# A macaron FFN and mLSTM layer on eight cores: another order of the mixer's tile, quartered x loads, TensorE sums for the last squares, and the state's copy on ScalarE

## The diff under test

The mixer's tile has another order of its projections: four `qk` instead of six now stand in the tail of the tile before, the others are spread over the start of the tile, and the `g` projections stand in pairs between the recurrence's steps. The pooling's levels become single events. The state's bf16 copy moves from VectorE to ScalarE. In the FFN stages x is loaded in quarters, and norm stores, norm loads, final scalings and background conversions stand at other places of the list. In the last pair of tiles the squares of the output norm are summed by TensorE (`sqp`) and the root is taken by ScalarE (`rootact`).

```diff
     def colsum(f, p, b, what, a):
-        later(1, "rsstore", f, p, b, what)
-        later(2, "rsload", f, p, b, what)
+        later(3, "rsstore", f, p, b, what)
+        later(7, "rsload", f, p, b, what)
...
-            later(3, "hT4", f, p, d)
+            later(8 if d < ND - 1 else 3, "hT4", f, p, d)
-                later(5, colsum, f, p - 1, 1, "out", 1)
+                later(9, colsum, f, p - 1, 1, "out", 1)
                 for k in range(KC):
-                    later(8 + 3 * k, "fin", f, p - 1, 0, k)
-                    later(30 + 3 * k, "fin", f, p - 1, 1, k)
-                later(42, "residual", f, p)
+                    later(9 + 3 * k, "fin", f, p - 1, 0, k)
+                    later(34 + 3 * k, "fin", f, p - 1, 1, k)
+                for q in range(4):
+                    later(44 + 4 * q, "residual", f, p, q)
...
-                xload(f, p + 1, 0, "slot")
+                for q in range(4):
+                    later(1 + 5 * q, "xload", f, p + 1, 0, ("slot", q))
             if d == 6 and (f or p) and not last:
-                norm_in(f, p + 1, 0, 3, 3)
+                norm_in(f, p + 1, 0, 5, 3)
-            if f == 0 and 1 <= p < NP - 1 and d % 2 == 0:
+            if f == 0 and 1 <= p < NP - 1 and d >= 7:
                 bg_next()
...
+            if P == 4 and f == 1 and last:
+                for n, k in enumerate(range(4, 8)):
+                    later(1 + n // 2, "sqp", f, p, 0, "out", k, asum, False, k == 7)
+                later(3, "rootact", f, p, 0, "out", asum, False)
+                bsum = o.bank(4 + ybank % 3)
+                last_sum.append(bsum)
+                for n, k in enumerate(range(4, 8)):
+                    later(3 + n // 3, "sqp", f, p, 1, "out", k, bsum, n == 0, False)
+                for k in range(KC):
+                    later(4 + k // 4, "fin", f, p, 0, k)
...
-    for n in range(12):
+    for n in range(3):
         o.step()
-    colsum(1, NP - 1, 1, "out", 1)
-    for _ in range(3):
-        o.step()
-    for k in range(KC):
-        ev("fin", 1, NP - 1, 0, k)
+    for k in range(4):
+        ev("sqp", 1, NP - 1, 1, "out", k, last_sum[0], False, k == 3)
+    ev("rootact", 1, NP - 1, 1, "out", last_sum[0], False)
     for k in range(KC):
         ev("fin", 1, NP - 1, 1, k)
...
     def conv(i, ch, r):
         ev("conv", i, ch, r)
-        later(1, "qsilu", i, ch)
+        later(2 if ch < 7 else 1, "qsilu", i, ch)
...
     def pool(i, g):
-        ev("pool", i, g)
-        later(3 + (g > 1), "yb", i, g)
+        ev("poolhalo", i, g)
+        for lv in range(g + 1):
+            later(lv, "pool", i, g, lv) if lv else ev("pool", i, g, 0)
+        later(3 + g, "yb", i, g)
...
-        run((qk, i, 6), (u, i, 0), (qk, i, 7), (oo, i, 0), (u, i, 1), (oo, i, 1), (v, i, 0), (oo, i, 2))
+        G2 = lambda: (gl.pop(0), gl.pop(0))
+        run((qk, i, 4), (u, i, 0), (oo, i, 0), (qk, i, 5), (u, i, 1), (oo, i, 1), (qk, i, 6), (oo, i, 2), (v, i, 0), (qk, i, 7),
+            (u, i, 2), (v, i, 1), (oo, i, 3))
         ev("weigh", i, 0)
-        run((SK, i, 0), (v, i, 1), (v, i, 2), (A, i, 0), (u, i, 2), (v, i, 3), (SK, i, 1), (oo, i, 3), gl.pop(0), (TT, i, 0))
-        run((A, i, 1), gl.pop(0), gl.pop(0), (SK, i, 2), (u, i, 3), gl.pop(0), (TT, i, 1))
-        run((A, i, 2), gl.pop(0), gl.pop(0), (SK, i, 3), gl.pop(0), gl.pop(0), (TT, i, 2))
-        run((A, i, 3), gl.pop(0), gl.pop(0), gl.pop(0), gl.pop(0), gl.pop(0))
+        run((SK, i, 0), (v, i, 2), (v, i, 3), (A, i, 0), (u, i, 3), gl.pop(0), (SK, i, 1), *G2(), (TT, i, 0))
+        run((A, i, 1), *G2(), (SK, i, 2), *G2(), (TT, i, 1))
+        run((A, i, 2), *G2(), (SK, i, 3), *G2(), (TT, i, 2))
+        run((A, i, 3), *G2(), gl.pop(0))
         ev("xsload", i, 2)
         ev("xsload", i, 3)
-        run((TT, i, 3), gl.pop(0), gl.pop(0), gl.pop(0))
+        run(gl.pop(0), (TT, i, 3), gl.pop(0))
...
-            run((gates, n), (qk, n, 0), (out, i, 0), (qk, n, 1), (out, i, 1), (gs, n), (out, i, 2), (qk, n, 2), (out, i, 3), (gm, n),
-                (out, i, 4), (qk, n, 3), (out, i, 5), (gend, n), (out, i, 6), (qk, n, 4), (out, i, 7), (qk, n, 5))
+            run((gates, n), (qk, n, 0), (out, i, 0), (out, i, 1), (gs, n), (qk, n, 1), (out, i, 2), (out, i, 3), (gm, n),
+                (qk, n, 2), (out, i, 4), (out, i, 5), (gend, n), (qk, n, 3), (out, i, 6), (out, i, 7))
...
+                elif kind == "decay":        # ScalarE's program
+                    i, c = a
+                    w.wait_ge(*has("gates", i))
+                    w.wait_ge(*own())
+                    w.wait_ge(*has("mem"))
+                    w.wait_ge(*has("Cf", *((i, c - 1) if c else (i - 1, 3))))
+                    w.wait_ge(*has("Aread", *((i, c - 1) if c else (i - 1, 3))))
+                    for hd in range(H):
+                        q = e.activation(Cbf[:, hd, :], Cf[:, hd, :], AF.Copy, scale=sm[:, i % 2, DEC, c, hd:hd + 1])
+                    q.then_inc(*done("a_state", ("Cbf", i, c)))
...
-                elif kind == "decay":        # VectorE's program
-                    for hd in range(H):
-                        q = e.tensor_single_scalar(Cbf[:, hd, :], Cf[:, hd, :], sm[:, i % 2, DEC, c, hd:hd + 1], ALU.mult)
-                    q.then_inc(*done("v_state", ("Cbf", i, c)))
```

More of the change, by code:

```diff
@@ L93, in work_order @@
     nunit = {"n": 0, "loaded": 0}
+    last_sum = []
     units = []
@@ L129, in colsum, with rootact @@
         ev("colsum", f, p, b, what, a, bk)
-        later(1, "rsstore", f, p, b, what)
-        later(2, "rsload", f, p, b, what)
-    def rootact(f, p, b, bk=None):
-        ev("rootact", f, p, b, bk or o.bank(7), bk is None)
+        later(3, "rsstore", f, p, b, what)
+        later(7, "rsload", f, p, b, what)
+    def rootact(f, p, b, what):
+        ev("rootact", f, p, b, what, o.bank(7), True)
     def apply_in(f, p, b, step, per):
@@ L234, in ffn @@
             if P == 2:
-                norm_out(f, p, 0, range(0, 4), 1, 1)
-                ev("xpart", f, p, 0, 0)
+                if f == 1 and last:
+                    asum = o.bank(7)
+                    for k in range(4):
+                        later(1 + k, "sqp", f, p, 0, "out", k, asum, k == 0, False)
+                else:
+                    norm_out(f, p, 0, range(0, 4), 1, 1)
+                later(3, "xpart", f, p, 0, 0)
                 if not last:
-                    xload(f, p + 1, 1, "temp")
+                    for q in range(4):
+                        later(q // 2 + 1, "xload", f, p + 1, 1, ("temp", q)) if q > 1 else ev("xload", f, p + 1, 1, ("temp", q))
                     for k in range(KC):
                         later(5 + k // 2, "sq", f, p + 1, 1, "in", k, 0)
-                    later(10, rootact, f, p + 1, 1)
+                    later(10, rootact, f, p + 1, 1, "in")
                     apply_in(f, p + 1, 1, 12, 2)
                     combos(f, p + 1, 16)
-            if P == 4:
+            if P == 4 and f == 1 and last:
[8 more added lines that the diff above has]
+                    later(4 + k // 4, "fin", f, p, 0, k)
+            elif P == 4:
                 norm_out(f, p, 0, range(4, 8), 1, 1)
@@ L247, in ffn @@
                 later(1, "xpart", f, p, 0, 4)
-                for k in range(4):
-                    later(7 + k, "sq", f, p, 1, "out", 4 + k, 1)
+                if f == 0 or not last:
+                    for k in range(4):
+                        later(7 + 2 * k, "sq", f, p, 1, "out", 4 + k, 1)
                 later(3, "xpart", f, p, 1, 4)
             if P == 3:
-                for k in range(4):
-                    later(7 + k, "sq", f, p, 1, "out", k, 1)
+                if f == 0 or not last:
+                    for k in range(4):
+                        later(11 + 2 * k, "sq", f, p, 1, "out", k, 1)
                 later(1, "xpart", f, p, 1, 0)
@@ L290, in work_order @@
         for k in range(KC):
-            ev("sqp", 0, 0, b, k, roots[b])
-        rootact(0, 0, b, roots[b])
+            ev("sqp", 0, 0, b, "in", k, roots[b], k == 0, k == KC - 1)
+        ev("rootact", 0, 0, b, "in", roots[b], False)
     for b in range(2):
@@ L356, in side @@
         for n, u in enumerate(preps[(i - 1) * 34 // 13:i * 34 // 13]):
-            later(4 + 17 * n, prep, u)
+            later(14 + 15 * n, prep, u)
     def qk(i, ch):
@@ L432, in mixer @@
         if i == 0:
-            later(13, colsum, 0, NP - 1, 1, "out", 1)
+            later(20, colsum, 0, NP - 1, 1, "out", 1)
             for k in range(KC):
-                later(10 + k, "fin", 0, NP - 1, 0, k)
-                later(21 + k, "fin", 0, NP - 1, 1, k)
+                later(13 + k, "fin", 0, NP - 1, 0, k)
+                later(31 + k, "fin", 0, NP - 1, 1, k)
             ev("xmload", 0)
             ev("wmix", "late")
-            later(19, "wmix", "last")
-            later(30, "wmix", "end")
-            run((gates, 0), (qk, 0, 0), (qk, 0, 1), (qk, 0, 2), (gs, 0), (qk, 0, 3), (gm, 0), (qk, 0, 4), (gend, 0), (qk, 0, 5))
```

(90 more changed lines are left out.)

## What the kernel has to compute

```python
D_MODEL, SEQ, CHUNK, N_HEADS, HEAD_DIM, D_FF = 1024, 8192, 64, 4, 128, 2816

def swiglu_ffn(x, w_gu, w_down):
    gate, up = jnp.split(x @ w_gu, 2, axis=-1)
    return (jax.nn.silu(gate) * up) @ w_down

def hybrid_mixer(h, ...):
    z = h @ w_in + b_in                        # [q|k, v, o, u_pool, gate_A, gate_B, i, f]
    qk = jax.nn.silu(causal_depthwise_conv(qk, conv_qk))
    q, k = jnp.split(qk, 2, axis=-1)
    y_a = mlstm_chunkwise(q, k, v, i_pre, f_pre)   # C = decay*C + w v k^T; h = (C q + scores v) / max(|n.q|, .)
    y_a = head_rms_norm(y_a) * head_norm_g * jax.nn.sigmoid(o)
    y_b = multiscale_pool(u) @ w_pool * pool_scale # trailing windows of 2, 4, 8, 16
    merged = jax.nn.sigmoid(gate_a) * (y_a @ p_a) + jax.nn.sigmoid(gate_b) * (y_b @ p_b)
    return merged @ w_out

x = x + 0.5 * swiglu_ffn(rms_norm(x, g1), w_gu1, w_down1)
x = x + hybrid_mixer(rms_norm(x, gm), ...)
x = x + 0.5 * swiglu_ffn(rms_norm(x, g2), w_gu2, w_down2)
return rms_norm(x, gf)
```

## Where the time went without the edit

| | before |
|---|---|
| profiled execution, us | 5604.77 |
| span of the slowest core, us | 5602.4 |
| TensorE busy | 5001.5 us (89%) |
| VectorE busy | 3074.0 us (55%) |
| ScalarE busy | 2077.3 us (37%) |
| GpSimd busy | 2282.7 us (41%) |
| granted TensorE clock, first FFN / mixer / second FFN | 0.94 to 0.99 / 0.93 to 0.95 / 0.99 to 1.00 |
| TensorE busy of 140 us, same three stages | 125 to 136 / 117 to 125 / 135 to 138 |

### Profiler output for the unedited kernel

One profiled execution on the slowest core, in us unless ns is written; L12 is line 12 of the kernel. 1 busy time (PEld: TensorE's weight loads), 2 busy tenths in 40 slices (PEclk: granted clock), 3 DMA queues, 4 the chain that ended last, 5 costly groups with the idle time before them and its releaser, 6 DMA issues.

```text
span 5602.4 us, 81939 instructions; the slowest of 8 cores (5520.1 to 5602.4 us)
## 1 busy us (share of the span) xinstructions
PE 5001.5 (89%) x23883; PEld 2258.8 (40%) x23883; DVE 3074.0 (55%) x5547; ACT 2077.3 (37%) x3848; POOL 2282.7 (41%) x2306
## 2 busy tenths in 40 slices
PE   6798999899999888888888888887999999999997
PEld 2243334344444433444443444343444444444443
DVE  5454545545555365656555655554555655655553
ACT  3333433334334233333333333333443443443442
POOL 3443434434344234443334433334444444444442
PEclk8899999999999989999999999998999999999999
DMA  9886878766666622223222222213575675675664
GB/s 204 210 221 181 224 186 203 223 182 207 196 198 205 207 86 72 77 76 84 66 80 70 78 78 77 71 51 114 165 227 168 207 227 163 211 228 159 217 205 139
DMA packets 231857, 873.97 MB, mean 156 GB/s; under 512 B 28800, under 2 KB 93696, under 8 KB 217344
## 3 DMA queue, kind: packets, MB, share of 16 engines
q1 hardware_dynamic: 204784, 821.53, 46.4%
q0 software_dynamic: 26640, 47.19, 6.0%
HBM read 737.73 MB, written 190.67 MB: 166 GB/s over the span
## 4 chain that ended last, share of the span: by engine, by line
PE 58%; DVE 11%; DMA 10%; POOL 8%; issue 7%; ACT 4%; SPq 1%; DVEq 1%; POOLq 0%; ACTq 0%
PE ps L746 29%; PE ps L760 17%; PE ps L726 6%; DVE ca L1246 5%; DMA ring<-gscr 4%; PE ps L884 3%; DMA ring<-dscr 2%; POOL ub L1470 2%; POOL hid L1414 2%; PE ps L893 1%; ACT ca L996 1%; DVE gbuf L1054 1%; DMA gscr<-ring 1%; DMA rsd<-rsm 1%; ACT zc L992 1%
## 5 line engine op out<-in xcount | busy, mean ns | idle before, releaser
L746 PE MATMUL ps<-xn,ring 128*128 128x512 bf16 x9856 | 2227.4, 387 | 191.4 <-DVE gbuf L1054 78.8
L746 PEld LDWEIGHTS ps<-xn,ring 128*128 128x128 bf16 x9856 | 964.5, 99 | 1434.2 <-issue 366.4
L1414 POOL TENSOR_TENSOR hid<-gbuf 128x512 bf16<-128x512 f32 x704 | 909.3, 1318 | 988.8 <-ACT gbuf L920 977.5
L760 PE MATMUL ps<-hid,ring 128*128 128x512 bf16 x4928 | 1090.2, 384 | 49.2 <-DMA ring<-dscr 45.7
L1054 DVE TENSOR_TENSOR gbuf<-gbuf,ps 128x512 f32<-128x512 f32 x1056 | 715.5, 686 | 613.8 <-PE ps L746 593.6
L910 ACT COPY gbuf<-ps 128x512 f32<-128x512 f32 x1056 | 605.8, 587 | 624.6 <-PE ps L746 497.9
L1395 POOL TENSOR_TENSOR acc<-acc,sqt 128x512 f32<-128x512 f32 x372 | 444.2, 1194 | 808.9 <-ACT sqt L936 774.7
L760 PEld LDWEIGHTS ps<-hid,ring 128*128 128x128 bf16 x4928 | 485.7, 99 | 646.2 <-issue 81.3
L1138 DVE SCALAR_TENSOR_TENSOR xs<-ps,xs 128x512 f32<-128x512 f32 x512 | 347.6, 690 | 548.6 <-PE ps L760 543.1
L726 PE MATMUL ps<-xnM,w_g 128*128 128x512 bf16 x2048 | 486.1, 394 | 0.0
L914 ACT ACTIVATE gbuf<-gbuf 128x512 f32<-128x512 f32 x352 | 221.8, 630 | 675.4 <-DVE gbuf L1054 674.4
(11 more groups left out here) (161 smaller groups left out, 4729.6 us busy)
## 6 DMA issues: line engine op xcount, KB each, us to landing
ring<-gscr SPq DMA_DIRECT2D x330, 896.0 KB, 6.5
ring<-dscr SPq DMA_DIRECT2D x224, 704.0 KB, 4.8
xs<-x SPq DMA_DIRECT2D x31, 2048.0 KB, 13.6
x<-xs SPq DMA_DIRECT2D x32, 1024.0 KB, 9.6
out<-xs SPq DMA_DIRECT2D x64, 512.0 KB, 7.2
hid<-x SPq DMA_DIRECT2D x14, 2048.0 KB, 12.1
gscr<-ring SPq DMA_DIRECT2D x22, 896.0 KB, 9.1
xm<-xs SPq DMA_DIRECT2D x16, 1024.0 KB, 8.2
```

What stands on the lines that cost most here:

```text
L746: mm = e.matmul(PS(b), ring[:, n % NRING, (q % 7) * 512 + k * 128:(q % 7) * 512 + (k + 1) * 128], xn[:, k, MOVING[P], :], start=k == 0 and ...
L760: mm = e.matmul(PS(b), ring[:, n % NRING, c:c + 128], hid[:, k, MOVING[P], :], start=k == 0 and P not in (6, 5, 3), stop=k == ND - 1, skip ...
L1414: e.tensor_tensor(hid[:, d, v, :], GB(t), GB(t2), ALU.mult).then_inc(*done("g_hid", ("hmul", f, p, d, tok, m), ("hid", f, p, v, d) if v != ...
```

## Measured

Change in run time: -0.42%.

The kernel after took 0.9958 of the time before (95% interval 0.9937 to 0.9978): about 24 of 5596 us. The times given are of undisturbed executions, 5556 to 5584 us after and 5577 to 5600 us before; disturbed ones, in which the cores of a die show a lower TensorE clock, are left out. The forecast was 5450 us.

What follows compares the result with a forecast made beforehand. The prediction took TensorE, busy 89% of the span, to set the time and priced its idle time: 112 (mixer) + 30 (first FFN) + 16 (end) = 158 us, from 5600 to about 5445; predicted 5450 us, range 5340 to 5580.

Steps and rivals of the forecast that it cites:

- The second FFN: Second FFN stage: TensorE has hardly any idle time there, so the change gives nothing.
- The first FFN: First FFN: TensorE waits 41.2 and 30.9 us for weight units in 1500 us; 30 us given back.
- The mixer: Mixer: TensorE's waits for q/k output, state copy and gate sums shrink by 7 us per tile together, 112 us.
- The gate sums' wait: Mixer: with less VectorE work around the gate sums, TensorE's wait shrinks by 1 of 3.4 us per tile.
- the copy's wait: Mixer: the state copy leaves VectorE, so TensorE's wait falls to the scores' arrival; 2.5 of 5.4 us per tile.
- The q/k wait: Mixer: spaced q/k projections keep their convolutions from queueing on VectorE; 3.5 of 5.7 us per tile given back.
- That ScalarE would hold up the copy: Mixer: in-order ScalarE delays the state copy; 3 us more per chunk over 64 chunks costs 190 us, ending about 5630 us.
- The end: After the last residual add: GpSimd's additions and the norm's DRAM trip go, about 4 us come in; 16 us gained.

## Review

### Why the prediction was wrong

The forecast was a gain of 150 us, to 5450 us; the kernel after took about 5570 us, a gain of 24 us by the ratio, near the upper end of the stated range. The main cause of this outcome is one line that the prediction didn't price. The four VectorE operations that combine a unit's hidden blocks were moved from 3 to 8 steps behind their unit. There they stand for 1.7 us ahead of the gate's sum, on which a chain hangs: ScalarE's silu, GpSimd's four products, the gate buffers that these free, ScalarE's copies out of PSUM into them, and TensorE. With that line alone put back, the kernel took 5435 us instead of 5567, and TensorE's wait for the copies fell from 158.6 to 51.8 us. The change's other parts are worth 2.8% together, and this line takes back 2.4 points of it.

Point by point:

- "The second FFN has hardly any idle time, and gives nothing." This is the step that failed. It read the absence of idle time (135 to 138 of 140 us busy) as the absence of risk, and put at nothing a stage in which the change moved VectorE's work. The stage lost 74 us net, with 16 saved at the end included, so about 90 us by itself: 87 of them came back with the line.
- The first FFN was to give 30 us, for weight units that land in time. Their waits did fall, from 72 to 22 us in 1500 us, but the stage took 1922.6 us, as before (1921.6): the waits for the copies rose from 17 to 68 us. With the line back the weight waits were 32 us and the stage took 1871.7 us, a gain of 50. Some of the fall to 22 us was thus the late line's own doing: put alone into the kernel before, it took these waits from 71 to 9 us on one core. The 72 us priced were also those of one core; over the eight cores before they ran from 28 to 73 us.
- The mixer was to give 112 us and gave 92. Only the total was near, its parts were not. The gate sums' wait, forecast to shrink by 1 of 3.4 us per tile, fell from 55 to 3 us over the span, and the copy's wait, of which under half was to go, went wholly (89.8 to 0.4 us).
- The q/k wait, which was to fall by 3.5 us per tile, rose instead, from 85 to 146 us over the span. The step that failed here is the spacing: it was to make the q/k output ready sooner, but the last head's scores came 16.9 us behind the last q/k projection, against 16.3 us before, while the new order put three items instead of five between the two and so brought TensorE to the scores 3.5 us sooner (6.9 against 10.4 us). This is read from the two traces; no run had the old distance with all else new.
- A wait for the keys, not forecast, grew from 18 to 53 us. With the copy back on VectorE and all else new, it was 24.8 us and the mixer took 1917 us: of the 92 us gained, 43 are the order's and 49 the copy's.
- Idle time was not all that the gate sums cost. In one tile before, eight output products right behind a wait of 3.97 us for them took 3.44 us, at a granted clock of 0.54 (near the lower level, 1.2 GHz), and eight right ahead of it, with TensorE busy before, 1.89 us at 1.00 (2.4 GHz). Over 15 tiles the 896 output products took 226.7 us before and 202.5 us after, where this wait is gone: 24 us that the sum, made of idle time alone, did not have. That most of them come from the products behind this wait is a reading of one tile and not tested.
- That ScalarE would hold up the copy, the way named in which the time could end slower, didn't happen: TensorE waited 0.4 us in all for it.
- The end was to give 16 us and gave 16.0 (31.3 to 15.3 us).

The sum of the terms, 158 us, was thus near what the change is worth without its one bad line (161 us, 5596 less 5435), and the forecast of 5450 us describes that kernel. That nearness is partly luck: without the line the first FFN gave 20 us more than its term and the mixer 20 us less, and inside the mixer larger gains than forecast were used up by losses that it didn't have. (5600 less 158 is 5442, not 5445; that changes nothing.) The diff showed the move of the line; it was not followed to what stands next in VectorE's queue.

That a late place in one engine's list can hold up three others rests on each engine working through its list in order. The Trainium skill says in "PSUM — Partial Sum Buffer", section "Engine vs sequencer instructions", that the queues of ScalarE, VectorE and GpSimd are strict FIFO. The trace agrees: VectorE ran the combinations at 4313.93 us and the gate's sum only at 4315.66 us, without a pause between them, and with the combinations two steps earlier in the list the kernel took 5431 us instead of 5567.

On the quartered loads, "DMA: Bandwidth & Descriptors" of the Trainium skill, section "Queues, rings and completion order", says that descriptors of one issuing engine's ring are taken in ring order on each DMA engine. No run here shows that order. What the profile shows is that an x load of 2048 KB took 13.6 us to land and one of 512 KB 7.6 us, both issued by SyncE as the weights are, and that the waits for weights in the first FFN were 72 us before and 32 us with all of the change but the late line. No run had the quarters alone, so how much is theirs and how much comes from the later stores and conversions stays open.

### What to carry to other kernels

A stage whose limiting engine never stands still can still lose from a reordering: look up, for each event that is moved, which operation it now stands directly ahead of in its engine's queue, and what hangs on that one. A place in the list is judged by its neighbours and not by how late it is: the same four operations cost nothing at 3 or 6 steps and 132 us at 8. When an operation is waited for, count the items between it and its reader: a new order that spaces the work but shortens that distance can lengthen the wait. When many edits are made at once, compare the stages one by one, as a gain of 92 us and a loss of 74 us look like a change that does nothing.

### What the runs showed of the hardware

Waits don't add up. Late combinations cost 132 us in the kernel after, and by the ratio only 70 us in the kernel before. The second FFN lost much the same in both (87 and 76 us); the difference lies in the first, where TensorE before waited 71 us for weight units anyway, on the core read, and 9 us with the late combinations. That one wait hid the other is the reading that fits; the granted clock of that stretch rose with it from 0.97 to 0.99, and the two were not separated.

Taking the 64 groups of small state copies from VectorE to ScalarE took away nearly all of a 75 us wait, and 28 us of it came back as a longer wait for GpSimd's weighted keys, which came no later than with the copy on VectorE (6.6 against 6.7 us from the scores to the start of the weighting). The first wait had covered part of the second. So 49 us, about two thirds of what the wait's size promised, remained in the mixer's length.
